# First block: parts of heads a and b and of the first branch chunk made between the last attention batches

**Profiler page.** One profiled execution on the slowest core, in us unless ns is written; L12 is line 12 of the kernel. 1 busy time (PEld: TensorE's weight loads), 2 busy tenths in 40 slices (PEclk: granted clock), 3 DMA queues, 4 the chain that ended last, 5 costly groups with the idle time before them and its releaser, 6 DMA issues. The chain is left out here.

```text
span 3066.1 us, 35630 instructions
## 1 busy us (share of the span) xinstructions
PE 2607.3 (85%) x13122; PEld 1896.7 (62%) x13122; DVE 2119.7 (69%) x4145; ACT 1083.8 (35%) x1971; POOL 588.1 (19%) x547
## 2 busy tenths in 40 slices
PE   8989999998999899899887676668999897666766
PEld 7958997896899797798543222225888653222222
DVE  6467664656666567454899888866664789888876
ACT  4355443435444365444212111113644321112111
POOL 0000000000000000000345444441000244444442
PEclk9999999999999999999998888888999998988888
DMA  6422553542345433243999999997434799999997
GB/s 259 165 97 98 181 191 130 206 169 79 122 176 188 153 141 138 73 166 126 405 427 417 427 426 427 426 427 316 158 124 158 297 420 420 426 427 427 426 426 312
DMA packets 112494, 810.81 MB, mean 264 GB/s; under 512 B 12736, under 2 KB 12736, under 8 KB 14272
## 3 DMA queue, kind: packets, MB, share of 16 engines
q0 software_dynamic: 73728, 536.90, 41.7%
q1 hardware_dynamic: 38592, 271.63, 24.3%
HBM read 807.44 MB, written 1.05 MB: 264 GB/s over the span
## 5 line engine op out<-in xcount | busy, mean ns | idle before, releaser
L3476 PE MATMUL ps<-arena 128*128 128x512 f32 x912 | 528.3, 731 | 231.3 <-ACT arena L3372 231.3
L167 DVE TENSOR_TENSOR ring_low<-ring,parts 128x2048 fp32r<-128x2048 f32 x216 | 492.1, 2291 | 315.5 <-ACT parts L161 312.0
L478 PE MATMUL ps<-parts,parts 128*128 128x256 f32 x2528 | 569.4, 283 | 13.4 <-DVE ring_low L167 10.0
L3476 PEld LDWEIGHTS ps<-arena 128*128 128x128 f32 x912 | 204.0, 233 | 541.8 <-ACT arena L3372 312.7
L478 PE MATMUL ps<-parts,ring_low 128*128 128x256 f32 x1824 | 512.0, 281 | 0.0
L161 ACT ACTIVATE parts<-ring 128x2048 fp32r<-128x2048 f32 x216 | 410.5, 1914 | 271.7 <-PE ps L486 108.6
L486 PE MATMUL ps<-parts,parts 128*128 128x512 f32 x1344 | 438.4, 396 | 7.7 <-DVE ring_low L167 5.7
L478 PEld LDWEIGHTS ps<-parts,parts 128*128 128x128 f32 x2528 | 427.8, 189 | 16.3 <-issue 10.8
L3199 POOL DMA_INDIRECT arena<-in_experts,stage_index x276 | 316.2, 1146 | 527.4 <-PE ps L3476 241.9
L3476 PE MATMUL ps<-ring,arena 128*128 128x512 f32 x616 | 318.3, 655 | 105.3 <-ACT arena L3372 104.9
L3247 DVE CUSTOM_DVE_ANT_0 arena<-arena 128x1024 f32<-128x1024 f32 x276 | 333.7, 1226 | 95.7 <-DMA arena<-in_experts,stage_index 92.9
(11 more groups left out here) (499 smaller groups left out, 2969.5 us busy)
## 6 DMA issues: line engine op xcount, KB each, us to landing
ring<-in_stream SPq DMA_DIRECT2D x249, 1024.0 KB, 4.8
arena<-in_experts,stage_index POOLq DMA_INDIRECT x276, 22.8
ring<-in_experts,stage_index POOLq DMA_INDIRECT x236, 24.5
gain_row<-in_gain_rows SPq DMA_DIRECT2D x4, 512.0 KB, 5.8
arena<-in_mem SPq DMA_DIRECT2D x2, 1024.0 KB, 5.5
arena<-in_stream SPq DMA_DIRECT2D x2, 1024.0 KB, 8.5
par<-in_params SPq DMA_DIRECT2D x4, 386.0 KB, 4.1
x<-in_x SPq DMA_DIRECT2D x1, 1024.0 KB, 4.8
```

The costliest lines, as they stand in the source:

```text
L167: dve.tensor_tensor(k.ring_low[v % SLOTS], whole, self.high_of(v).bitcast(F32), ALU.subtract).then_inc(self.ph.sem("chunk_split"), 1)
L478: last = pe.matmul(self.ps[:, 2 * pair + f // 2, (f % 2) * T:(f % 2 + 1) * T], w[:, f * P:(f + 1) * P], x[:, k, :], start=(k == 0 and i == ...
L3476: last = pe.matmul(k.ps[:, bank + n, :], diag[:, s % ROWS, :], rows[row_of[s]][:, D + n * BLK:D + (n + 1) * BLK], start=(s % SLOTS_PER_TOK ...
```

**Timings so far.**

| what | value |
|---|---|
| median of 3 runs | 3069.84 us (3063.81 to 3073.9) |
| profiled execution, its own time | 3067.95 us |
| its span | 3066.1 us |
| TensorE matmul busy | 2607.3 us (85%) |
| VectorE busy | 2119.7 us (69%) |
| ScalarE busy | 1083.8 us (35%) |
| filler matmuls in the whole kernel (line 531) | 180, about 378 ns each |
| 245 to 255 us: TensorE, VectorE, ScalarE busy | 6.21, 4.08, 5.83 us |
| 265 to 275 us: TensorE, VectorE, ScalarE busy | 10.00, 7.38, 3.77 us |
| granted clock from 235 to 305 us | 1.00 |

**Reference program.**

```python
def hybrid_layer(x, ...):
    ...
    o_a = nsa_attention(...)             # selected, window and compressed attention
    o_b = swa_sink_attention(...)
    o_c = mla_attention(...)             # latent attention

    g = jax.nn.sigmoid((h @ w_branch_gate).astype(jnp.float32)).astype(x.dtype)
    g_a, g_b, g_c = jnp.split(g, 3, axis=-1)
    merged = g_a * (o_a @ w_branch_a) + g_b * (o_b @ w_branch_b) + g_c * (o_c @ w_branch_c)
    x = x + merged @ w_out
    ...
```

**Change tried.** The high and low parts of head groups a and b (`heads_high`, `oT_low`) and of the first branch chunk (two halves of 1024 columns, in a buffer `branch_high` of their own) are made inside the attention phase: head group b after batch 13's and 14's steps, the chunk's halves in iterations 15 and 16, head group a in iteration 18. The back phase makes head group c alone and starts its split of chunks at the second one. The filler matmuls at its start are gone, and TensorE waits there for head group c alone.

```diff
...
-    def __init__(self, k, ph, start, without=0, quarters=False):
+    def __init__(self, k, ph, start, without=0, quarters=False, ready={}):
         self.k, self.ph, self.quarters = k, ph, quarters
-        self.first, self.last = ph.first_chunk, k.next_chunk - without
+        self.first, self.last = ph.first_chunk + len(ready), k.next_chunk - without
         self.done = {"high": self.first, "low": self.first}
         self.high, self.end = k.at_parts(start, self.HIGH_SLOTS, CHUNK)
-        self.home = {}
+        self.home = dict(ready)
...
         i = block % CHUNK_BLOCKS
+        if v < self.first:
+            return
         if self.quarters and v == self.first and i < CHUNK_BLOCKS - 1:
...
         self.kC, _ = k.at(ARENA - 32 * 4 * N_CMP, MT, 8, 96)
+        self.branch_high, _ = k.at_parts(a - MT * 8 * 96, CHUNK)
         self.hid, self.hid2 = self.kvcT[:, 0, :], self.kvcT[:, 1, :]
...
         spare, shared = k.ps[:, 7, :], k.ps[:, 5, :]
+        branch = k.next_chunk
+        halves = [slice(i * CHUNK // 2, (i + 1) * CHUNK // 2) for i in range(2)]
...
+                def heads_low(i, turn):
+                    dve.wait_ge(ph.sem("heads_high"), turn)
+                    dve.tensor_tensor(z.oT_low[:, i], z.oT[:, i], z.heads_high[:, i].bitcast(F32), ALU.subtract
+                                      ).then_inc(ph.sem("heads_split"), 1)
+
+                def branch_low(i):
+                    dve.wait_ge(ph.sem("branch_high"), i + 1)
+                    cols = halves[i]
+                    dve.tensor_tensor(k.ring_low[branch % SLOTS][:, cols], k.ring[:, branch % SLOTS, cols], z.branch_high[:, cols].bitcast(F32),
+                                      ALU.subtract).then_inc(ph.sem("branch_split"), 1)
+
                 mask(0)
...
                         take_heads(7)
+                        heads_low(1, 1)
+                    if 15 <= b <= 16:
+                        branch_low(b - 15)
+                    if b == 18:
+                        heads_low(0, 2)
                 for b in range(nb - 2, nb):
...
                     act.sem_inc(ph.sem("up_copied"), 1)
+
+                def heads_high(i, outs):
+                    act.wait_ge(ph.sem("out_copied"), outs)
+                    act.activation(z.heads_high[:, i], z.oT[:, i], ACT.Copy).then_inc(ph.sem("heads_high"), 1)
+
+                def branch_high(i):
+                    if i == 0:
+                        k.wait_chunk(act, branch)
+                        act.wait_ge(ph.sem("c_copied"), 8)
+                    act.activation(z.branch_high[:, halves[i]], k.ring[:, branch % SLOTS, halves[i]], ACT.Copy
+                                   ).then_inc(ph.sem("branch_high"), 1)
...
                         take_key(6)
+                    if b == 18:
+                        heads_high(0, 16)
                     copy(b)
...
                         exps(b + 2)
+                    if b == 13:
+                        heads_high(1, 12)
+                    if 15 <= b <= 16:
+                        branch_high(b - 15)
...
         assert a <= z.branch_end
-        split = Split(k, ph, z.branch_end)
+        split = Split(k, ph, z.branch_end, ready={ph.first_chunk: z.branch_high})
         scaled, a = k.at(split.end, 2, T)
...
-                k.keep_busy(pe, 7, 8)
                 for i, lin in enumerate(lins):
-                    pe.wait_ge(ph.sem("heads_split"), i + 1)
+                    if i == 2:
+                        pe.wait_ge(ph.sem("heads_split"), 1)
                     k.linear_T(pe, ph, lin, (z.heads_high[:, i], z.oT_low[:, i]), split)
...
                 split.first_high(act, 1)
-                for i in range(3):
-                    act.activation(z.heads_high[:, i], z.oT[:, i], ACT.Copy).then_inc(ph.sem("heads_high"), 1)
+                act.activation(z.heads_high[:, 2], z.oT[:, 2], ACT.Copy).then_inc(ph.sem("heads_high"), 1)
                 split.high_for(act, lins[2], 0, 1)
...
-                def heads_low(i):
-                    dve.wait_ge(ph.sem("heads_high"), i + 1)
-                    dve.tensor_tensor(z.oT_low[:, i], z.oT[:, i], z.heads_high[:, i].bitcast(F32), ALU.subtract
-                                      ).then_inc(ph.sem("heads_split"), 1)
-
                 def merged_low(n):
...
                 split.first_low(dve, 1)
-                for i in range(3):
-                    heads_low(i)
+                dve.wait_ge(ph.sem("heads_high"), 1)
+                dve.tensor_tensor(z.oT_low[:, 2], z.oT[:, 2], z.heads_high[:, 2].bitcast(F32), ALU.subtract).then_inc(ph.sem("heads_split"), 1)
                 for i, lin in enumerate(lins):
...
                         split.low_for(dve, lin, n, 2 if (i, n) < (2, 1) else 1)
```

**After the run.** The kernel now needs 0.85% more time.

The changed kernel takes 3094.21 us (median of 6 runs, 3090.52 to 3101.55) against 3069.61 us before (6 runs, 3063.81 to 3073.9): 24.6 us more, a ratio of 1.0085 with a 95% interval of 1.007 to 1.01. The profiled execution took 3092.89 us with a span of 3091.0 us. TensorE's matmul busy time went from 2607.3 to 2611.2 us although 16 filler matmuls are gone (each leaves two records in the trace, and these went from 180 to 148), and VectorE's from 2119.7 to 2121.9 us. So the loss is hardly work; it is idle time and slow time.

The account below looks back on a forecast made before the run. The start of branch a's matmuls in the first block's two layers was taken as deciding. Per layer 12.1 us added less 5.4 removed gave 6.7, 13.4 in two: 3083, and 3085 with the clock risk; range 3075 to 3094.

Parts of the forecast that it names:

- head group b's pieces, before batch 15: Attention phase, VectorE's queue: head group b's low part pushes everything behind it, 1.1 us added per layer.
- first chunk half, batch 15 to 16: Iteration 15: VectorE's low half waits for ScalarE's high half behind batch 17's exponentials, 4.7 us added per layer.
- second chunk half, 16 to 17: Iteration 16: the same wait repeated behind batch 18's exponentials, about 4.1 us added per layer.
- head group a's pieces, 18 to 19: Iteration 18: head group a's high part follows batch 19's exponentials, then its low part; 2.2 us added per layer.
- removed gap: Attention handover at 253.4 us to first branch matmul at 258.82: the change removes it all, 5.4 us per layer.
- lost lookahead: Last attention batches: scaling falls behind exponentials two batches ahead; 4.7 us in iteration 15, about 4.1 in iteration 16.
- lie inside the gap and save nothing by themselves: Filler matmuls at the handover to the branches: removing them was claimed to give no saving beyond the gap's 5.4 us.
- the term for the lower clock: At the handover: TensorE idling longer without filler may lose about 2 us more per layer, chance somewhat under one half.
- one earlier stretch with a granted clock of 0.53: Earlier in this attention phase, 10 us long; cited as the sign that a lower clock might come at the handover.

**Why the direction was right and the size too small.**

The kernel became 24.6 us slower (3069.61 to 3094.21). The prediction said about 15 us (3085, range 3075 to 3094), and the median lies 0.2 us above its range.

**The main cause of the measured outcome** is the place of the three low parts in VectorE's queue. The low halves of the branch chunk and head group a's low part stand ahead of the scaling of the next batch, and each waits for a high part that ScalarE makes only after the exponentials of a batch further ahead. VectorE idles 3.37, 3.09 and 2.70 us per layer before them, and the next batch's scaling, which needs none of it, comes late. Moved one step later in the same queue, with the same work and no filler matmuls put back, the three cost so little that the kernel took 3074.76 us against 3072.0 before. The place costs twice: about 6.3 us net per layer by the waits themselves, and about 4.9 us more because TensorE, idle for 5.12 and 4.00 us meanwhile, then runs at the lower of its two clocks for part of the time.

Step by step, per layer, as time added between the openings of two batches' scaling. "At full clock" is the changed kernel with filler matmuls in TensorE's idle stretches, which kept the granted clock at 1.00; both columns are layer 1 of the profiled execution:

| step | predicted | at full clock | as changed |
|---|---|---|---|
| head group b's pieces, before batch 15 | 1.1 | 1.1 | 1.1 |
| first chunk half, batch 15 to 16 | 4.7 | 4.3 | 4.3 |
| second chunk half, 16 to 17 | 4.1 | 4.1 | 4.3 |
| nothing moved, 17 to 18 | 0 | -0.2 | -0.2 |
| head group a's pieces, 18 to 19 | 2.2 | 2.4 | 3.2 |
| batch 19 to first branch matmul | -5.4 | -5.4 | -4.1 |
| sum | 6.7 | 6.3 | 8.7 |
| branch matmuls at the lower clock | see below | 0 | 2.5 |

- The removed gap was read rightly: 5.4 us per layer, as measured at full clock.
- The lost lookahead (the next batch's scaling waits for exponentials that ran two batches ahead before) was read rightly, but for a slip in one term: the prediction's own times, 241.8 + 1.0 + 1.2 less 239.6, give 4.4 us for the first chunk half and not 4.7, and 4.3 were measured. With just two waits for the exponentials put into the kernel before, and nothing moved, VectorE idled 2.19 and 1.76 us, and the scalings of batches 16 and 17 came 4.1 us later in all; the rest of the 11.7 us added at full clock (6.3 + 5.4) are the moved pieces, one after the other on ScalarE and VectorE.
- That the filler matmuls "lie inside the gap and save nothing by themselves" left out what they do for the clock. Without them, and with nothing else changed, the kernel took 3078.25 us against 3072.0, and the branch matmuls took 2.2 us longer per layer. This is no part of the 24.6 us, though: the change removes the gap as well, and with the three low parts one step later the stretch of branch matmuls took 31.40 us without these fillers, against 31.43 before.
- **The step that failed is the term for the lower clock.** The cost of TensorE's lower clock was put at about 2 us per layer with a chance of somewhat under one half, so about 1 us per layer in the forecast. It came in both layers of the profiled execution and cost 4.9 us in each: 2.4 in the tail, where turns, scores and value matmuls lie on the chain, and 2.5 in the first 5.8 us of branch matmuls, at a granted clock of 0.51. That is about 10 us in the two layers where 2 were counted. With fillers in TensorE's idle stretches the clock stayed at 1.00 and the kernel took 3085.46 us, 13.5 us over the 3072.0 of its own comparison; the prediction had 13.4 us without a clock term.
- The reason for the chance was too weak. The forecast leaned on one earlier stretch with a granted clock of 0.53, and didn't set the idle stretches of TensorE that its own sum implied (4.7 and 4.1 us longer waits) beside it. In the trace of the changed kernel TensorE idles 5.12 and 4.00 us ahead of two turns.

About 2 us of the 24.6 aren't in these steps; which part of the kernel they come from was not settled, and the rest of the kernel differs by up to 7.5 us between the traces (2958.0 to 2965.5).

**What to carry to other kernels.**

Where work is moved into the idle slots of a software pipeline, check what each moved piece waits for, and put it in the queue behind everything that is ready sooner; a piece in two steps on two engines wants its second step an iteration after its first. Here the same work made the kernel 24.6 us slower at one place in one queue and at most a few microseconds slower one step later (2.8 us, with an interval that reaches zero). And where such a change makes TensorE wait a few microseconds, price the clock on both sides, in the waits and in the matmuls that follow, before dropping filler matmuls that seem to do nothing. Fillers that are put ahead of work on the chain can delay it in turn.

**What the runs showed of the hardware that was not expected.**

The lower clock costs twice. In the changed kernel a turn of four 128x128 tiles took 1.11 us after 5.12 us of idle TensorE, and 0.66 us in the kernel before (both from the timeline); 27 matmul records then filled the first 5.8 us of the branches. TensorE's busy time rose by 3.9 us over the kernel although 16 filler matmuls were gone. In the kernel before, eight filler matmuls per layer, 3.7 us of otherwise idle TensorE time, are worth 2.2 us of later matmuls per layer.

The clock also differed between places with the same work ahead of them. In the kernel with the low parts one step later and four filler matmuls each ahead of the turns of batches 17 and 18, TensorE never paused longer than 0.72 us in the 10 us before the scores of batch 19, in either layer. In layer 1 the granted clock stayed at 1.00 from 232 to 256 us; in layer 2 it was 0.58 from 766 to 768 us and 0.50 from 768 to 772 us, and those scores took 3.78 us in place of 1.99. What set the two layers apart is not shown.
